# A layer's prompt residual, norm and h inside its last two expert units, the sample's 32 columns behind the last V sums

## The chip, the cores and the metric

The kernel runs on one core of one Trainium2 chip. The time is the device time of one execution in microseconds (us). The engines are TensorE (PE, with its weight loads as PEld), VectorE (DVE), ScalarE (ACT), GpSimd (POOL), and SyncE (SP), which only issues transfers. 16 DMA engines carry all transfers.

## The reference

One inference step of a two-layer decoder trunk, in float32, for 256 prompt tokens and a sample of 8 sequences with 4 tokens each (32 columns), so 288 token columns of 1024 channels. Each layer is a token mixer (a gated convolution in layer 0, RWKV-7 in layer 1) and then an expert mixer that looks up 16 of 16,384 experts for each token and head. The part that matters here, cut from the reference:

```python
x = x + gt_m[:, None, :] * y
h = modulate(rmsnorm(x, g_ffn[i]), sh_f, sc_f)
x = x + gt_f[:, None, :] * peer_ffn(h, ...)      # the end of a layer
...
# the next layer begins with
h = modulate(rmsnorm(x, g_mix[i]), sh_m, sc_m)
hs = jnp.concatenate([prev[:, None, :], h[:, :-1]], axis=1)
xx = hs - h                                      # token differences
xr, xw, xk, xv, xa, xg = [h + xx * mix[i] for i in range(6)]
# after the last layer
return rmsnorm(x, g_final), ...
```

Rmsnorm sums the squares of a token over its channels; no token needs another one, except in `xx`, where a prompt token needs the one before it.

## The kernel before, in words

Channels lie on the 128 partitions, in 8 chunks `c` (`DC`), and the 288 token columns in the free dimension: columns 0 to 255 are the prompt (`NP_TOK`), 256 to 287 the sample. `X` is the residual stream, `H` the modulated norm. The program is one instruction list per engine, written by hand; engines meet at semaphores, and each list runs in its own order. A result in PSUM is a `group` in one of 8 banks. Groups take banks in turn by the table `STAGES`; while the experts run, the stages named there rotate over banks 0 to 2 only, since banks 3 to 7 hold the regrouped indices and coefficients, the V sums and the rows of h. A group waits until its bank was freed by whoever read it last.

The expert mixer of a layer (`experts`) runs in 18 units (`UNITS`). A unit has 128 pairs of a token and a head; units 0 to 7 are prompt tokens 0 to 127, 8 to 15 prompt tokens 128 to 255, and units 16 and 17 are the sample. For each of its 16 choices `k`, POOL gathers one row of the U table and one of the V table for each partition (L1859, 512 KB a gather), through rings of 8 slots each. DVE multiplies a U row with h and sums it (`z_of`, L1438); ACT applies Gelu to the 16 sums (`gelu`, L1066); DVE and PE turn them into a matrix `ST` (`spread_coefs`, `regroup_coefs`, `place_coefs`, L1430); PE multiplies `ST` with the V rows into two PSUM banks (`v_sums`, L651, four calls `q` of 4 choices each, each call frees its 4 slots at its end). While unit u is summed on PE, DVE does the z of unit u+1. In POOL's list each V gather of unit u is followed by the U gather of unit u+1; unit 17's V gathers have none between them. ACT copies the V sums of a tile out after units 7, 15 and 17 (`expert_rows`, L1089, into `OACC`): the prompt's two tiles are copied out by the beginning of unit 16, the sample's after unit 17.

Then follows, in both layers, for all 288 columns: PE turns `OACC` back to channels (L700 for the prompt, L701 for the sample), DVE adds it to `X` with the gate (`residual`, L1283 to L1289, chunk by chunk), ACT squares the chunk (L1008), PE sums the squares with a matrix of ones (`norm`, L545), DVE scales (L1255), ACT takes the root (L1016), DVE the reciprocal (L1258). Behind layer 0 the modulated `H` comes next (DVE L1261 to L1268, ACT L1021), and `rwkv` begins: per chunk the token differences (L1530, L1531) and the first mixed input `XI0` (L1524), on which PE's first small projections wait (L720, three groups: the first on `XI0`, the second on `XI1`, the third on `BON`, each mixed by 8 instructions of L1524). Two tiles of the conditioning projection (`ada("ad9")`, L529 and L519) stand between norm and `rwkv` on PE. Behind layer 1 the final norm is multiplied out chunk by chunk (L1272) and SP writes `y` in four transfers (L487).

## Time and profile before

| what | value |
|---|---|
| median of 3 runs | 2279.63 us (2278.97 to 2281.64) |
| the profiled execution, its own time | 2280.28 us |
| its span in the profile | 2278.5 us |
| mean granted clock of TensorE | 0.816 of 2.4 GHz |
| busy: PE, DVE, ACT, POOL | 1610.5, 1327.5, 296.9, 1104.2 us |
| moved by DMA | 718.64 MB |

The span is what the profile covers; the execution's own time is 1.78 us longer. Busy times overlap and don't add up to the span. Experts of layer 0 run from about 300 us to 1026 us, those of layer 1 from about 1530 us to 2258 us.

### The profile page before, as it was taken

The numbers are of one execution on the slowest core, as the hardware profiler recorded it, in microseconds if no ns is written. First come the engines' busy times: TensorE is split into PE (matmuls) and PEld (weight loads), VectorE is DVE, ScalarE is ACT, GpSimd is POOL, SyncE is SP. The second block draws the span as 40 slices with busy tenths as digits, with TensorE's granted clock in tenths as the row PEclk, the third lists the DMA queues.
The fourth block names the chain that finished last, engine by engine and source line by source line (L and its number), as shares of the span: only waits on it lengthen the run. The fifth ranks groups of instructions, "written<-read, shape, count | busy, mean of one in ns | idle before, by whom it ended". The sixth has DMA issues, their size and how long they took to land.

```text
span 2278.5 us, 25997 instructions
## 1 busy us (share of the span) xinstructions
PE 1610.5 (71%) x9952; PEld 727.4 (32%) x9952; DVE 1327.5 (58%) x3302; ACT 296.9 (13%) x605; POOL 1104.2 (48%) x1218
## 2 busy tenths in 40 slices
PE   6998955556656666578999997895665566655656
PEld 3776721001100010115768895672101101010112
DVE  1033577667666666438355546377667666667643
ACT  3111110010100100004122220111010100100001
POOL 2000456777777777650000000056777777777772
PEclk9999988877777677679999997997667877678678
DMA  9664599999999999992341003479999999999995
GB/s 405 237 253 186 212 388 409 409 409 409 407 408 402 405 404 408 410 347 113 147 185 40 3 12 125 154 303 337 410 409 409 409 400 409 406 407 407 403 407 212
DMA packets 176379, 718.64 MB, mean 315 GB/s; under 512 B 19712, under 2 KB 20224, under 8 KB 169344
## 3 DMA queue, kind: packets, MB, share of 16 engines
q0 software_dynamic: 165888, 604.05, 67.2%
q1 hardware_dynamic: 8208, 106.78, 11.8%
q10 hardware_dynamic: 2160, 6.14, 0.7%
q8 instruction: 79, 1.29, 0.2%
q14 instruction: 44, 0.36, 0.0%
HBM read 712.99 MB, written 3.91 MB: 315 GB/s over the span
## 4 chain that ended last, share of the span: by engine, by line
PE 33%; DMA 32%; POOL 16%; DVE 10%; issue 8%; ACT 1%; DVEq 0%; POOLq 0%; SPq 0%; ACTq 0%
DMA ARENA<-in_peer_u,CURU 19%; PE ps L557 16%; POOL ARENA L1859 16%; DMA ARENA<-in_peer_v,CURV 12%; PE ps L651 5%; DVE ARENA L1438 3%; PE ps L811 3%; PE ps L529 2%; PE ps L840 1%; PE ps L519 1%; DMA W<-in_w_ada 1%; PE ps L848 1%; PE ps L545 1%; PE ps L729 1%; PE ps L720 0%
## 5 line engine op out<-in xcount | busy, mean ns | idle before, releaser
L651 PE MATMUL ps<-ARENA,ST 128*32 128x512 f32 x2304 | 849.2, 884 | 491.7 <-DMA ARENA<-in_peer_v,CURV 401.5
L1438 DVE SCALAR_TENSOR_TENSOR ARENA<-ARENA,ps 128x1024 f32<-128x1024 f32 x576 | 700.9, 1220 | 423.4 <-DMA ARENA<-in_peer_u,CURU 414.4
L1859 POOL DMA_INDIRECT ARENA<-in_peer_u,CURU x576 | 543.5, 944 | 576.7 <-DVE GX L1389 400.8
L1859 POOL DMA_INDIRECT ARENA<-in_peer_v,CURV x576 | 540.5, 938 | 252.9 <-issue 152.5
L651 PEld LDWEIGHTS ps<-ARENA,ST 128*32 128x32 f32 x2304 | 128.5, 133 | 1134.3 <-DMA ARENA<-in_peer_v,CURV 874.3
L557 PE MATMUL ps<-H,W 128*128 128x288 f32 x1024 | 260.9, 417 | 2.8 <-DVEq L1750 2.8
L557 PEld LDWEIGHTS ps<-H,W 128*128 128x128 f32 x1024 | 199.3, 196 | 60.9 <-issue 3.2
L1899 POOL MEMSET W<- 128x4128 f32 x1 | 3.5, 3537 | 312.3 <-PE ps L811 312.3
L1057 ACT ACTIVATE GX<-GX 128x16 f32<-128x16 f32 x36 | 7.8, 216 | 1089.5 <-DVE GX L1389 1089.5
L557 PE MATMUL ps<-ARENA,W 128*128 128x288 f32 x512 | 125.0, 407 | 0.0
L557 PEld LDWEIGHTS ps<-ARENA,W 128*128 128x128 f32 x512 | 97.4, 190 | 26.4
L811 PE MATMUL ps<-W 64*64 64x64 f32 (+1 forms) x2112 | 69.1, 225 | 10.0 <-DVEq L1229 9.8
L811 PEld LDWEIGHTS ps<-W 64*64 64x64 f32 (+1 forms) x2112 | 67.5, 141 | 11.4 <-DVEq L1229 11.1
L1247 DVE SCALAR_TENSOR_TENSOR GA<-ADA,PAR 128x72 f32<-128x72 f32 x4 | 0.9, 233 | 120.2 <-ACTq L1035 87.7
L592 PE MATMUL ps<-ARENA,CONS 128*32 128x16 f32 x288 | 10.4, 208 | 85.7 <-DVE ARENA L1426 85.7
L1283 DVE SCALAR_TENSOR_TENSOR X<-ps,ADA,X 128x256 f32<-128x256 f32 x32 | 15.5, 483 | 93.2 <-PE ps L701 50.4
L529 PE MATMUL ps<-W,CT 128*32 128x512 f32 x384 | 53.2, 690 | 17.4 <-ACT CT L972 10.2
L977 ACT ACTIVATE ARENA<-ps 128x288 f32<-128x288 f32 (+3 forms) x76 | 37.8, 518 | 127.3 <-PE ps L557 76.7
L592 PEld LDWEIGHTS ps<-ARENA,CONS 128*32 128x32 f32 x288 | 6.6, 123 | 130.4 <-DVE ARENA L1426 129.5
L1438 DVE DVE_READ_ACCUMULATOR ARENA<-ARENA,ps 128x1 f32 x576 | 47.7, 83 | 0.0
L1057 ACT ACT_TABLE_LOAD x32 | 41.1, 1283 | 30.6 <-DVE GX L1389 29.9
L977 ACT ACTIVATE W<-ps 128x512 f32<-128x512 f32 (+3 forms) x51 | 29.4, 577 | 115.4 <-PE ps L811 71.7
(249 smaller groups left out, 1431.8 us busy)
## 6 DMA issues: line engine op xcount, KB each, us to landing
W<-in_w_ada SPq DMA_DIRECT2D x24, 2048.0 KB, 10.9
W<-in_peer_wq SPq DMA_DIRECT2D x8, 2048.0 KB, 8.9
W<-in_conv_w_in SPq DMA_DIRECT2D x6, 2048.0 KB, 14.4
ARENA<-in_peer_u,CURU POOLq DMA_INDIRECT x576, 8.9
ARENA<-in_peer_v,CURV POOLq DMA_INDIRECT x576, 8.9
W<-in_conv_w_out SPq DMA_DIRECT2D x2, 2048.0 KB, 9.6
W<-in_rwkv_wk SPq DMA_DIRECT2D x2, 2048.0 KB, 9.7
W<-in_rwkv_wv SPq DMA_DIRECT2D x2, 2048.0 KB, 8.4
```

The costliest lines, as they stand in the source:

```text
L519: m = pe.matmul(o[:, m4 * NCOND:(m4 + 1) * NCOND], ADR[j % 2][:, m4 * P:(m4 + 1) * P], sel[:, 0:NCOND], start=True, stop=True)
L529: m = pe.matmul(o[QUAD * g:QUAD * (g + 1), :], CT[:, k, 0:QUAD], W[:, t % WRING, k, :], start=(k < 4), stop=(k >= 4))
L545: m = pe.matmul(o[:, 0:TOK], ones[:], SQ[:, c, :], start=(c == 0), stop=(c == DC - 1))
L557: m = pe.matmul(o[:, 0:TOK], W[:, t % WRING, k, (m0 % 4) * P:(m0 % 4 + 1) * P], rhs[:, k, :], start=(k == 0), stop=(k == DC - 1))
L651: m = pe.matmul(ps[QUAD * j:QUAD * (j + 1), ACC_BANK + i, :], ST[:, k, :], RVV[:, v_slot(k), i * 512:(i + 1) * 512], start=(lu % 8 == 0 an ...
L729: done(pe.matmul(o[:, 0:TOK], L2[0:n, i, c * P:(c + 1) * P], LM[0:n, i, :], start=True, stop=True))
L811: m = pe.matmul(o[r, j * nb:(j + 1) * nb], left[r, j, :], right[r, j, :], start=True, stop=True)
L840: m = pe.matmul(o[rows, h % 8 * HS:h % 8 * HS + HS], left(h), right(h), start=first and h == 8 * q, stop=False, skip_group_check=True)
L977: act.activation(dst, src(o), func, **kw).then_inc(free, 1)
L1057: act.activation(GX[:], GX[:], ACT.Exp).then_inc(s_gexp, 1)
L1438: v.scalar_tensor_tensor(RU[:, k % RING, :], RU[:, k % RING, :], 1.0, HROW, ALU.mult, ALU.mult, accum_out=ZB[:, u % 2, k:k + 1]).then_inc( ...
L1859: pool.indirect_dma_start(ring[:, slot, :], None, tab, bass.IndirectOffsetOnAxis(ap=idx, axis=0)).then_inc(landed[slot], 16)
```

## The change

The prompt's columns and the sample's are treated apart at the end of each layer. In unit 16, PE turns the prompt's sums back in pieces of 3, 3 and 2 chunks between the calls of `v_sums`, DVE adds chunk after chunk to `X` behind the z of choices 6, 7, 8, 10, 11, 12, 14 and 15 (`RES_AT`), and ACT squares them (into `SQP`, a place of its own). In unit 17, PE sums the prompt's squares between the first and the second call of `v_sums`, and root, reciprocal and `H` of the prompt follow; behind layer 0 also the token differences. The sample's residual, norm and h stand behind the last V sums, in single instructions over all 8 chunks. The products of `ad9` move from behind the norm to between the sample's residual and its norm on PE. `y` becomes two outputs: the prompt's part goes out from `H` in four transfers, the sample's (`ys`, from `SMP`) in one.

```diff
+RES_AT = (6, 7, 8, 10, 11, 12, 14, 15)
...
 @block.sync
             for c in range(0, DC, 2):
                 sp.wait_ge(s_hf, c + 2)
-                sp.dma_start(out["y"][:, c:c + 2, :], H[:, c:c + 2, :]).then_inc(s_out, 16)
-            sp.wait_ge(s_out, 16 * (DC // 2))
+                sp.dma_start(out["y"][:, c:c + 2, :], H[:, c:c + 2, 0:NP_TOK]).then_inc(s_out, 16)
+            sp.wait_ge(s_hf, DC + 1)
+            sp.dma_start(out["ys"], SMP).then_inc(s_out, 16)
+            sp.wait_ge(s_out, 16 * (DC // 2 + 1))
...
 @block.tensor, experts(layer)
+                def prompt_residual(cs):
+                    for c in cs:
+                        o = group(f"res{layer}", c)
+                        for i in range(2):
+                            m = pe.matmul(o[:, i * P:(i + 1) * P], OACC[:, i, c * P:(c + 1) * P], ident[:], start=True, stop=True)
+                        done(m)
+                def prompt_norm():
+                    o = group(f"nrp{layer}", 0)
+                    for c in range(DC):
+                        pe.wait_ge(s_sq, DC * (2 * layer + 2) + c + 1)
+                        m = pe.matmul(o[:, 0:NP_TOK], ones[:], SQP[:, c, :], start=(c == 0), stop=(c == DC - 1))
+                    done(m)
...
                         v_sums(lu, 0)
+                        if lu == UNITS - 2:
+                            prompt_residual(range(0, 3))
+                        if lu == UNITS - 1:
+                            prompt_norm()
                         v_sums(lu, 1)
                     if lu + 1 < UNITS:
                         regroup_indices(u + 1)
+                    if lu == UNITS - 2:
+                        prompt_residual(range(3, 6))
                     v_sums(lu, 2)
+                    if lu == UNITS - 2:
+                        prompt_residual(range(6, 8))
                     v_sums(lu, 3)
                 pe.wait_ge(acc_free, 2 * 3 * (layer + 1))
-                for c in range(DC):
-                    o = group(f"res{layer}", c)
-                    for i in range(2):
-                        pe.matmul(o[:, i * P:(i + 1) * P], OACC[:, i, c * P:(c + 1) * P], ident[:], start=True, stop=True)
-                    m = pe.matmul(o[:, NP_TOK:TOK], OACC[:, 2, c * P:(c + 1) * P], sel[:], start=True, stop=True)
-                    done(m)
+                o = group(f"rss{layer}", 0)
+                for c in range(DC):
+                    m = pe.matmul(o[:, c * NS_TOK:(c + 1) * NS_TOK], OACC[:, 2, c * P:(c + 1) * P], sel[:], start=True, stop=True)
+                done(m)
+                if layer == 0:
+                    ada_products("ad9", 0)
+                    ada_products("ad9", 1)
+                pe.wait_ge(s_sqs, layer + 1)
+                o = group(f"nrs{layer}", 0)
+                for c in range(DC):
+                    m = pe.matmul(o[:, 0:NS_TOK], ones[:], SQS[:, c, :], start=(c == 0), stop=(c == DC - 1))
+                done(m)
...
 @block.scalar, experts(layer), in the loop over lu
+                    if lu == UNITS - 2:
+                        for c in range(DC):
+                            act.wait_ge(s_xready, DC * (2 * layer + 2) + c + 1)
+                            act.activation(SQP[:, c, :], X[:, c, 0:NP_TOK], ACT.Square).then_inc(s_sq, 1)
+                    if lu == UNITS - 1:
+                        root_and_h(2 * layer + 2, NP_TOK)
...
                 expert_rows(UNITS - 1)
+                act.wait_ge(s_xs, layer + 1)
+                act.activation(SQS, X[:, :, NP_TOK:TOK], ACT.Square).then_inc(s_sqs, 1)
+                if layer == 0:
+                    copy("ad9", 0, ADR[0])
+                    copy("ad9", 1, ADR[1])
+                act.wait_ge(s_mss, layer + 1)
+                act.activation(rms[:, NP_TOK:TOK], rms[:, NP_TOK:TOK], ACT.Sqrt).then_inc(s_rmss, 1)
...
 @block.vector
+            def sample_norm(layer):
+                o, free = take(f"rss{layer}", 0)
+                V.do(v.tensor_tensor(SMP..., o[:, 0:DC * NS_TOK]..., per_step(gate_of(2 * layer + 1)), ALU.mult))
+                free_bank(free)
+                V.chain(v.tensor_tensor(X[:, :, NP_TOK:TOK], X[:, :, NP_TOK:TOK], SMP, ALU.add))
+                v.sem_inc(s_xs, 1)
+                o, free = take(f"nrs{layer}", 0)
+                V.do(v.tensor_scalar(rms[:, NP_TOK:TOK], o[:, 0:NS_TOK], 1.0 / D, EPS, ALU.mult, ALU.add), s_mss)
+                ...
+                V.chain(v.reciprocal(rstd[:, NP_TOK:TOK], rms[:, NP_TOK:TOK]))
+                if layer == 0:
+                    sample_h(2)
+                else:
+                    ...
...
                         z_of(u + 1, k)
+                        if lu == UNITS - 2 and k in RES_AT:
+                            prompt_residual(RES_AT.index(k))
...
             experts(0)
-            gains("ad8", (2,))
-            norm(2)
+            prompt_differences()
+            sample_norm(0)
             rwkv()
```

How the lists change is shown at two places. The first is PE's list in units 16 and 17 of layer 0. In `L651`/`L662` eight rows of matmuls are one call of `v_sums`; `CONS` marks the regrouping of indices (L582, L593) and coefficients (L592, L603), `ident` the turning back, `ones` the sum of squares. Before:

```order
L592 MATMUL ps<-ARENA,CONS 32x16 x4
L651 MATMUL ps<-ARENA,ST 32x512 x16
L582 MATMUL ps<-ARENA,CONS 32x16 x4
L651 MATMUL ps<-ARENA,ST 32x512 x16
L592 MATMUL ps<-ARENA,CONS 32x16 x4
L651 MATMUL ps<-ARENA,ST 32x512 x32
L700 MATMUL ps<-ident,ARENA 128x128 x2
L701 MATMUL ps<-sel,ARENA 128x32
```

And now, from the first call of unit 16 to the last of unit 17:

```order
L662 MATMUL ps<-ARENA,ST 32x512 x8
L699 MATMUL ps<-ident,ARENA 128x128 x6
L662 MATMUL ps<-ARENA,ST 32x512 x8
L593 MATMUL ps<-ARENA,CONS 32x16 x4
L699 MATMUL ps<-ident,ARENA 128x128 x6
L662 MATMUL ps<-ARENA,ST 32x512 x8
L699 MATMUL ps<-ident,ARENA 128x128 x4
L662 MATMUL ps<-ARENA,ST 32x512 x8
L603 MATMUL ps<-ARENA,CONS 32x16 x4
L662 MATMUL ps<-ARENA,ST 32x512 x8
L707 MATMUL ps<-ARENA,ones 128x256 x8
L662 MATMUL ps<-ARENA,ST 32x512 x24
```

The 16 turning matmuls of the prompt moved in front of the last six calls of `v_sums`, in three pieces, and the 8 sums of squares in front of the last three. On ACT at the same place, before (the copy of the prompt's second tile, Gelu of unit 17, the copy of the sample's tile, then squares and root):

```order
L1089 ACTIVATE ARENA<-ps 128x512 x2
L1064 ACTIVATE warm<-ident 128x1
L1066 ACTIVATE GL<-ZB 128x16
L1089 ACTIVATE ARENA<-ps 128x512 x2
L1008 ACTIVATE ARENA<-X 128x288 x8
L1016 ACT_TABLE_LOAD
L1016 ACTIVATE rms<-rms 128x288
```

And now:

```order
L1128 ACTIVATE ARENA<-ps 128x512 x2
L1148 ACTIVATE ARENA<-X 128x256 x8
L1103 ACTIVATE warm<-ident 128x1
L1105 ACTIVATE GL<-ZB 128x16
L1056 ACT_TABLE_LOAD
L1056 ACTIVATE rms<-rms 128x256
L1060 ACTIVATE H<-ARENA,ADA,GA 128x256 x8
L1128 ACTIVATE ARENA<-ps 128x512 x2
L1157 ACTIVATE ARENA<-X 128x256
L1017 ACTIVATE scr<-ps 128x512
L1017 ACTIVATE ST<-ps 128x512
L1162 ACTIVATE rms<-rms 128x32
```

The prompt's eight squares stand ahead of the Gelu of unit 17, and root and `H` ahead of the last copy. The second place is DVE's list behind the last V sums of layer 0. Before, from the last chunk of the residual on:

```order
L1289 TENSOR_TENSOR X<-X,tmpS 128x32
L1247 SCALAR_TENSOR_TENSOR GA<-ADA,PAR 128x72
L1255 TENSOR_SCALAR rms<-ps 128x288
L1258 RECIPROCAL rstd<-rms 128x288
L1261 TENSOR_TENSOR ARENA<-X,rstd 128x8x32
L1263 TENSOR_TENSOR ARENA<-X,rstd 128x256
L1264 TENSOR_TENSOR ARENA<-ARENA,GA 128x8x32
L1265 TENSOR_TENSOR H<-ARENA,ADA 128x8x32
L1268 TENSOR_TENSOR ARENA<-X,rstd 128x256 x7
L1516 COPY TOKM<-TOKM 32x8
L1520 TENSOR_TENSOR ARENA<-H 128x8x8x3
L1521 TENSOR_TENSOR ARENA<-CT,H 128x8x8
```

And now, from the last token difference of the prompt on:

```order
L1609 TENSOR_SCALAR ARENA<-H 128x1
L1335 TENSOR_TENSOR ARENA<-ps,ADA 128x256
L1338 TENSOR_TENSOR X<-X,ARENA 128x8x32
L1341 TENSOR_SCALAR rms<-ps 128x32
L1344 RECIPROCAL rstd<-rms 128x32
L1297 TENSOR_TENSOR ARENA<-X,rstd 128x8x32
L1301 TENSOR_TENSOR ARENA<-ARENA,GA 128x8x32
L1302 TENSOR_TENSOR H<-ARENA,ADA 128x8x32
L1613 COPY TOKM<-TOKM 32x8
L1617 TENSOR_TENSOR ARENA<-H 128x8x8x3
L1618 TENSOR_TENSOR ARENA<-CT,H 128x8x8
L1621 SCALAR_TENSOR_TENSOR ARENA<-ARENA,PAR,H 128x288 x32
```

Everything from L1335 on waits for the last V sums; what stands ahead of it (residual, norm, `H` and differences of the prompt) doesn't. The 32 mixing instructions of L1621 now follow each other without differences between them.

## Rows read from the trace of the kernel before

**Rows 1.** The page: its first line, and ACT's DMA queue (packets, MB, share).

```profile
span 2278.5 us, 25997 instructions
...
q10 hardware_dynamic: 2160, 6.14, 0.7%
```

**Rows 2.** Windows: length, busy of PE, PEld, DVE, ACT, POOL; PEclk, DMA share, GB/s.

```profile
2192.00:2232.00 40.00, 25.59 (x78) 4.20 (x79) 19.81 (x35) 0.37 (x2) 25.79 (x28) 0.65 1.02 405
2234.00:2246.00 12.00, 8.64 (x34) 1.59 (x34) 0.69 (x1) 0.00 (x0) 7.50 (x8) 0.99 0.80 272
2246.00:2254.00 8.00, 6.54 (x20) 0.93 (x18) 0.00 (x0) 0.00 (x0) 3.75 (x4) 1.00 0.96 354
```

**Rows 3.** Timeline of units 16 and 17 of layer 1: start, length, instruction, idle before.

```profile
2230.32 3.62 PE L651 MATMUL ps<-ARENA,ST 128*32 128x512 f32 x10 [0.62 <-DMA ARENA<-in_peer_v,CURV]
...
2232.85 0.22 ACT L1066 ACTIVATE GL<-ZB 128x16 f32<-128x16 f32 x1 [40.48 <-DVE ARENA L1438]
...
2236.57 3.05 PE L651 MATMUL ps<-ARENA,ST 128*32 128x512 f32 x12 [0.19 <-DMA ARENA<-in_peer_v,CURV]
...
2243.98 2.68 PE L651 MATMUL ps<-ARENA,ST 128*32 128x512 f32 x12 [1.02 <-DMA ARENA<-in_peer_v,CURV]
...
2246.16 0.94 POOL L1859 DMA_INDIRECT ARENA<-in_peer_v,CURV  x1 [2.31 <-PE ps L651]
...
2249.89 0.94 POOL L1859 DMA_INDIRECT ARENA<-in_peer_v,CURV  x1 [0.31 <-issue]
```

**Rows 4.** Timeline of layer 1 behind the last V sums.

```profile
2257.69 1.08 ACT L1089 ACTIVATE ARENA<-ps 128x512 f32<-128x512 f32 x2 [24.62 <-PE ps L651]
...
2272.45 3.52 DVE L1272 SCALAR_TENSOR_TENSOR H<-X,PAR,rstd 128x288 f32<-128x288 f32 x8
2273.43 2.91 SPq L487 DMA_DIRECT2D out_y<-H  x4
```

**Rows 5.** Timeline of layer 0 behind the last V sums.

```profile
1024.51 1.90 PE L651 MATMUL ps<-ARENA,ST 128*32 128x512 f32 x10 [0.20 <-DMA ARENA<-in_peer_v,CURV]
...
1026.45 1.09 ACT L1089 ACTIVATE ARENA<-ps 128x512 f32<-128x512 f32 x2 [25.21 <-PE ps L651]
...
1028.28 0.69 PE L700 MATMUL ps<-ident,ARENA 128*128 128x128 f32 x4
1028.49 0.48 DVE L1283 SCALAR_TENSOR_TENSOR X<-ps,ADA,X 128x256 f32<-128x256 f32 x1 [25.44 <-PE ps L701]
...
1032.97 3.16 PE L545 MATMUL ps<-ARENA,ones 128*128 128x288 f32 x12
...
1038.15 3.64 PE L529 MATMUL ps<-W,CT 128*32 128x512 f32 x32
...
1039.31 1.95 DVE L1258 RECIPROCAL rstd<-rms 128x288 f32<-128x288 f32 x1 [0.51 <-ACT rms L1016]
...
1041.72 1.06 PE L519 MATMUL ps<-sel,scr 128*128 128x9 f32 x8
...
1042.09 0.42 DVE L1264 TENSOR_TENSOR ARENA<-ARENA,GA 128x256 f32<-128x256 f32 x1
...
1042.55 0.42 DVE L1265 TENSOR_TENSOR H<-ARENA,ADA 128x256 f32<-128x256 f32 x1
...
1045.59 0.16 DVE L1516 COPY TOKM<-TOKM 32x8 f32<-32x8 f32 x1
...
1046.75 0.52 DVE L1524 SCALAR_TENSOR_TENSOR ARENA<-ARENA,PAR,H 128x288 f32<-128x288 f32 x1
...
1055.07 11.53 DVE L1524 SCALAR_TENSOR_TENSOR ARENA<-ARENA,PAR,H 128x288 f32<-128x288 f32 x25
...
1059.37 9.86 PE L720 MATMUL ps<-ARENA,W 128*64 128x288 f32 x32 [2.97 <-DVEq L1540]
```

**Rows 6.** Timeline of a unit in layer 0: DVE with two SBUF inputs, POOL beside it.

```profile
700.64 0.76 DVE L1379 TENSOR_TENSOR ARENA<-ARENA 128x256 f32<-128x256 f32 x2
...
700.90 0.97 POOL L1859 DMA_INDIRECT ARENA<-in_peer_u,CURU  x1 [0.30 <-DVE ARENA L1438]
```

More of the change, by code:

```diff
@@ new lines, in norm, with prompt_norm @@
+                for c in range(1, DC):
+                    V.do(v.tensor_tensor(HN[:, c, 0:NP_TOK], X[:, c, 0:NP_TOK], rstd[:, 0:NP_TOK], ALU.mult), s_hn)
+                V.sync()
+            def prompt_norm(layer):
+                o, free = take(f"nrp{layer}", 0)
+                V.do(v.tensor_scalar(rms[:, 0:NP_TOK], o[:, 0:NP_TOK], 1.0 / D, EPS, ALU.mult, ALU.add), s_ms)
+                free_bank(free)
+                v.wait_ge(s_rms, 2 * layer + 3)
+                V.chain(v.reciprocal(rstd[:, 0:NP_TOK], rms[:, 0:NP_TOK]))
+                for c in range(DC):
+                    if layer == 0:
+                        V.do(v.tensor_tensor(HN[:, c, 0:NP_TOK], X[:, c, 0:NP_TOK], rstd[:, 0:NP_TOK], ALU.mult), s_hn)
+                    else:
+                        V.do(v.scalar_tensor_tensor(H[:, c, 0:NP_TOK], X[:, c, 0:NP_TOK], col("g_final", c), rstd[:, 0:NP_TOK],
+                                                    ALU.mult, ALU.mult), s_hf)
@@ L1476, in unit @@
                         place_coefs(u)
+                        prompt_norm(layer)
                         return
+                    if lu == UNITS - 2 and layer == 0:
+                        gains("ad8", (2,))
                     if lu == 0:
@@ L1501, in unit, with prompt_residual @@
                         pass
+                def prompt_residual(c):
+                    o, free = take(f"res{layer}", c)
+                    V.do(v.scalar_tensor_tensor(X[:, c, 0:NP_TOK], o[:, 0:NP_TOK], gate_of(2 * layer + 1)[:, c, 0:1], X[:, c, 0:NP_TOK],
+                                                ALU.mult, ALU.add))
+                    free_bank(free)
+                    v.sem_inc(s_xready, 1)
                 def ends(u):
@@ L1508, in experts, with prompt_differences @@
                     unit(lu)
-                residual(lambda c: (f"res{layer}", c), 2 * layer + 1)
             def by_chunk(f):
                 return f[:, :, 0:NP_TOK].rearrange("p c (q t) -> p c q t", t=CHUNK)
+            def prompt_differences():
+                for c in range(DC):
+                    v.wait_ge(s_hp, 2 * DC + c + 1)
+                    V.do(v.tensor_tensor(XX[:, c, 1:NP_TOK], H[:, c, 0:NP_TOK - 1], H[:, c, 1:NP_TOK], ALU.subtract))
+                    V.do(v.tensor_scalar(XX[:, c, 0:1], H[:, c, 0:1], -1.0, None, ALU.mult))
             def rwkv():
```

115 lines of the change are left out of this document (59 added, 56 removed).

## The prediction

> **What bounds the kernel now.** I read the windows by stage first, then the timeline at the end of each layer, then the chain of waits. While the experts run, DMA is the bound: in the unit before the last of layer 1 the engines' DMA share is 1.02 at 405 GB/s, and PE, DVE and POOL each have idle time (PE 25.59 of 40 us busy at a mean clock of 0.65, DVE 19.81) [rows 2]. Work put on PE or DVE there costs nothing as long as the slots come free in time. At the end of a layer it is the other way round. The last V sums of layer 0 end at 1026.41, those of layer 1 just before ACT's copy at 2257.69; from there no gather is left, and a single file of PE, DVE and ACT steps carries the time: 20.8 us to the end of the span behind layer 1 (2278.5 - 2257.69), and 32.96 us behind layer 0 until PE starts the second small projection at 1059.37, having waited 2.97 us for DVE [rows 1, 4, 5]. From then on PE has work, so what comes earlier there brings all of rwkv earlier. These two stretches are what the change shortens. The reader should see in the rows that all but the first steps of them are prompt work on 256 columns, whose sums were complete a unit earlier.
>
> **Layer 0, now.** I rebuild the stretch from the end of the last V sums, step by step. ACT's copy, with the gap before it: 1.13 [rows 5]. The sample's eight turning matmuls: they load 128 columns of weights and stream few, like the eight-record row of the conditioning turn (1.06); eight matmuls are sixteen records, 2.1 [rows 5]. The products of `ad9` now stand here: 3.64 [rows 5]. Beside them DVE does gate and add (chained, 0.46 from start to start) and ACT the square, some 1.4 in all, hidden. Then the sample's eight sums of squares, again 2.1. Sum so far with a handover of 0.05: 9.0. Scale, root and reciprocal of 32 columns: no row shows them; the 32-partition copy takes 0.16 and the 288-column reciprocal 1.95, so the three lie between 0.5 and about 3. They are nearer the short row, and with handovers I take 0.9. Three chained multiplications and additions for the sample's h at 0.46: 1.4. The copy of `TOKM` and the sample's differences: 0.7 (from 1045.59 to the first mix at 1046.75 is 1.16, of which some 0.45 is the first prompt difference) [rows 5]. Eight mixes into `XI0`, each waited for: before, they came every 1.19 (1046.75 to 1055.07 for seven) with a difference between; unwaited ones come every 0.46 (11.53 for 25). Both are bounds, 3.7 and 9.5; without the differences I take 0.62 each, 5.0. Eight mixes into `XI1` at 0.46, 3.7, and 0.15 to PE. Together 20.8 instead of 32.96: **12.2 us less**. If PE's first group, at half clock, falls behind DVE (32 records take 9.86, so sixteen at twice that 9.9 instead of 5.0), it ends 1.1 behind the second mix: inside the range. The rest of rwkv shifts as a whole; its first weights follow `ad9`'s products, which end earlier too.
>
> **Layer 1, now.** Copy 1.08, handover 0.1, sample's turning 2.1, gate and add 0.9, square with its handovers 0.5, sums 2.1, scale, root and reciprocal 0.9, two multiplications 0.9, and what lies behind the last DVE instruction, which ended at 2275.97, 2.53 [rows 1, 4, 5]. Sum 11.1 instead of 20.8: **9.7 us less**. That last term may be a little shorter, since 128 KB leave instead of 288.
>
> **What the moved work costs where it goes.** Unit 16 on PE: eight chunks of two matmuls, 0.69 each at full clock [rows 5], 5.5 us, 11 at half clock; PE has 14.4 idle there [rows 2], and each of the three pieces stands ahead of V rows that land at the gathers' pace. I cost it at nothing; without idle time it would cost up to 11. On DVE eight residuals of 0.48 [rows 5] between z's: per choice DVE is busy 1.24 of 2.5 [rows 2], so they fit. ACT's squares stand ahead of the Gelu of unit 17, and the eighth waits for the residual behind the last z: residual 0.48, square about 0.45, two more handovers and the table-warming step come to 1.3 before a Gelu that ran at 2232.85 [rows 3]. What is late next is `ST` and the first V sums of unit 17; but those finish on the fourth V row, which lands at 2236.57, by when the delayed `ST` is there. Nothing again, at most 1.3.
>
> The tight place is the prompt's sum of squares, behind the first call of unit 17. It is 16 records; 12 records of 288 columns took 3.16 [rows 5], so 16 of 256 take 3.75. PE has from 2239.6 (end of the row at 2236.57) to 2243.98, when the eighth V row lands [rows 3]: 4.4, from which the early sums of two choices take about 0.9. That comes out 0.3 late at worst, nothing at best, since the row's end already holds sums of the next choice; I take nothing. POOL's last four V gathers, from 2246.16, had waited 2.31 for this very call [rows 3], so each us too many here is a us on the end. The prompt's root, reciprocal and `H` then lie beside 14 us of V sums, with some 7 to spare.
>
> **The transfers of y.** The prompt's part now leaves while the last V gathers come in: four transfers of 256 KB, 1.05 MB, from about 2246. In 2246 to 2254 the DMA engines moved 354 GB/s against 405 in the units [rows 2], so 8 us have 0.41 MB to spare, and the other 0.64 MB takes 1.6 us from the gathers. Lower bound 0, if writes run beside reads. Upper bound by the nearest row for small packets: ACT's queue spent 0.7% of the span on 2160 packets, 0.118 us on one engine for each 2.8 KB; at that price 1024 packets of 1 KB need 7.6 us, less 1.0 of spare, 6.5 [rows 1]. Bytes decided in every other queue, so **I take 1.6 us more**. The Trainium skill ("DMA: Bandwidth & Descriptors", section on issuing engines) says that transfers from SP and POOL run on the same 16 engines and interleave; by that the lower bound falls away, and the sum stays as it is.
>
> DVE's new work in those 8 us reads two SBUF operands beside POOL's gathers. In the trace a gather that fell on two such DVE instructions took 0.97, against 0.94 at 2246.16 [rows 3, 6]: 0.03, and the sum has nothing for it. If POOL stood still instead, the eight multiplications of the prompt (3.52 for 288 columns [rows 4], so 3.1 for 256) would come on the last gathers; that is the third rival. The Trainium skill ("GPSIMD Engine Reference", Specifications) says that POOL shares its SBUF interfaces with VectorE and contends with instructions of two SBUF inputs. That rule would speak against this change; the row shows next to nothing of it.
>
> **Sum.** 12.2 + 9.7 - 1.6 = 20.3 us less than the profiled execution's 2280.28: **2260.0 us**. The median before is 0.65 lower than that execution, which is inside the range. What a measurement can tell from no change is 0.2%, 4.6 us.
>
> **Rivals.**
> 1. *The prompt's sum of squares runs late*, because PE comes to it at half clock. Mean clock was 0.99 over 2234 to 2246 and 0.65 in the unit before [rows 2]; the delayed `ST` puts a longer pause between the two. Then 7.5 + 1.8 against 4.4: 4.9 us for each layer, 2265 if in one, **2269.8** in both. Chance 0.13.
> 2. *The change does what it says behind layer 1 only*, since something other than DVE sets the pace of rwkv's beginning (PE's clock, or a weight tile). Against it: PE's 2.97 of waiting for DVE [rows 5]. Time 2280.28 - 9.7 + 1.6 = **2272.2**. Chance 0.05.
> 3. *POOL's last gathers are held by DVE*, as above: 3.1 us in each layer, **2266.2**. Chance 0.06.
> 4. *Slower: PE holds the gathers in unit 16.* PE's list is in order: the fourth chunk waits for a bank that DVE frees behind choice 6, the sixth behind choice 8, and all V sums behind them wait too. Up to 3.4 us (14.4 idle less 11 at half clock) it costs nothing; beyond, V slots come free late, and with DMA full every us counts. It decides from 3.4 + 10.1 us of holding in each layer on, and at 12.5 beyond the idle time in each gives **2285**. The U gathers behind choice 8 need only slots of the first call, already summed, so I see no such cycle. Chance 0.04.
>
> **How the numbers follow.** Forecast 0.70, with its own range of 2256 (y free, mixes at 0.46, short small steps) to 2264.9 (y by packets); 0.02 for a gain that ends within 0.2%. The range for 8 in 10 reaches from 2255.5 to 2269, over most of the first and all of the third rival. Faster by over 0.2%: 0.70 + 0.13 + 0.05 + 0.06 = 0.94; within 0.2%: 0.02; slower: 0.04.
>
> **What the changed profile would show.** Right: ACT's last copy starts within 2 us of where it did in layer 0 (1026.45) and, in layer 1, 12 us earlier plus y's delay; from there 11 us to the end, and PE's second small projection 21 us behind the copy's start. The eight residuals lie between z's with DVE's U waits shorter. POOL's wait ahead of the last four gathers stays near 2.3. Wrong: that wait grown by several us (first rival), gathers longer than 1 us beside DVE (third), last V row landing more than 3 us later relative to its issue (y by packets), or PE idle in unit 16 on DVE with the DMA share under 0.95 (fourth).

## The result and the profile after

In a first set of four executions the changed kernel took 2260.45 us (median; 2257.51 to 2263.21) against 2279.45 of the kernel before: ratio 0.9909, 95% interval 0.9889 to 0.993. Six more executions in a later set had a median of 2264.55 (2257.34 to 2271.46), ratio 0.9934, 0.9916 to 0.9952. It is faster by 15 to 19 us; 2260.0 was predicted. The execution profiled first took 2263.02, 17.26 less than that of before, where the sum had 20.3. Its page begins so:

```profile
span 2261.3 us, 26051 instructions
```

The timeline of layer 0 behind the last V sums answers to [rows 5] (start, length, instruction, and in brackets the idle time before and what ended it):

```profile
1026.15 1.09 ACT L1128 ACTIVATE ARENA<-ps 128x512 f32<-128x512 f32 x2 [6.38 <-PE ps L662]
1027.29 1.97 PE L734 MATMUL ps<-sel,ARENA 128*128 128x32 f32 x16 [1.18 <-ACT ARENA L1128]
1029.19 5.33 PE L524 MATMUL ps<-W,CT 128*32 128x512 f32 x32
...
1034.45 1.97 PE L742 MATMUL ps<-ARENA,ones 128*128 128x32 f32 x16
...
1039.60 16.18 DVE L1621 SCALAR_TENSOR_TENSOR ARENA<-ARENA,PAR,H 128x288 f32<-128x288 f32 x32
1040.32 7.02 PE L761 MATMUL ps<-ARENA,W 128*64 128x288 f32 x16 [2.13 <-DVEq L1628]
...
1048.56 8.17 PE L761 MATMUL ps<-ARENA,W 128*64 128x288 f32 x32 [1.22 <-DVEq L1633]
...
1052.58 3.69 PEld L761 LDWEIGHTS ps<-ARENA,W 128*128 128x128 f32 x16 [0.44 <-DVEq L1633]
...
1056.66 0.51 PE L770 MATMUL ps<-W 64*128 64x288 f32 x1
```

ACT's copy starts where it did (1026.45 before). From it to the second small projection it is 22.41 us, not 32.92; the 32 mixes follow each other every 0.51. The expansion behind the small projections (L770) began at 1069.16 before, so it comes 12.5 us earlier. Before, the weights of the third small projection and the expansion stood here:

```profile
1065.08 3.69 PEld L720 LDWEIGHTS ps<-ARENA,W 128*128 128x128 f32 x16 [0.44 <-issue]
...
1069.16 2.20 PE L729 MATMUL ps<-W 64*128 64x288 f32 x8
```

The timeline of the last unit of layer 1 answers to [rows 3, 4]:

```profile
2218.55 1.90 PE L662 MATMUL ps<-ARENA,ST 128*32 128x512 f32 x10 [1.51 <-DMA ARENA<-in_peer_v,CURV]
...
2220.96 0.08 DVE L1516 DVE_READ_ACCUMULATOR ARENA<-ARENA,ps 128x1 f32 x1
2220.96 0.48 DVE L1589 SCALAR_TENSOR_TENSOR X<-ps,ADA,X 128x256 f32<-128x256 f32 x1
2221.63 0.42 ACT L1148 ACTIVATE ARENA<-X 128x256 f32<-128x256 f32 x1 [2.15 <-DVEq L1592]
...
2222.04 0.20 ACT L1105 ACTIVATE GL<-ZB 128x16 f32<-128x16 f32 x1
...
2223.70 4.25 PE L662 MATMUL ps<-ARENA,ST 128*32 128x512 f32 x16 [0.81 <-DVE ST L1508]
...
2227.88 3.72 PE L707 MATMUL ps<-ARENA,ones 128*128 128x256 f32 x16
2228.22 0.94 POOL L1952 DMA_INDIRECT ARENA<-in_peer_v,CURV  x1 [2.83 <-PE ps L662]
...
2231.53 2.76 PE L662 MATMUL ps<-ARENA,ST 128*32 128x512 f32 x18
...
2233.76 0.94 POOL L1952 DMA_INDIRECT ARENA<-in_peer_v,CURV  x1 [0.87 <-PE ps L662]
...
2235.24 2.75 SPq L492 DMA_DIRECT2D out_y<-H  x4
...
2237.58 0.93 POOL L1952 DMA_INDIRECT ARENA<-in_peer_v,CURV  x1 [0.30 <-issue]
...
2245.65 0.20 PEld L662 LDWEIGHTS ps<-ARENA,ST 128*32 128x32 f32 x8 [1.47 <-DMA ARENA<-in_peer_v,CURV]
...
2248.64 1.09 ACT L1128 ACTIVATE ARENA<-ps 128x512 f32<-128x512 f32 x2 [16.12 <-PE ps L662]
2249.77 2.34 PE L734 MATMUL ps<-sel,ARENA 128*128 128x32 f32 x16 [1.18 <-ACT ARENA L1128]
...
2253.71 3.62 PE L742 MATMUL ps<-ARENA,ones 128*128 128x32 f32 x16 [1.59 <-ACT ARENA L1157]
2257.37 0.19 DVE L1341 TENSOR_SCALAR rms<-ps 128x32 f32<-128x32 f32 x1 [4.22 <-PE ps L742]
```

The eighth residual and its square stand between the last product and the Gelu, which starts 1.00 us behind the product's end (2221.04) instead of 0.03. The last gather is issued at 2237.58 and its row is summed from 2245.65 on: 8.07 us, where it was 5.86 ([rows 3]: 2249.89; its row was summed from 2255.75 on). Before, the last product and these sums stood so:

```profile
2232.74 0.08 DVE L1438 DVE_READ_ACCUMULATOR ARENA<-ARENA,ps 128x1 f32 x1
...
2255.75 1.91 PE L651 MATMUL ps<-ARENA,ST 128*32 128x512 f32 x10 [0.17 <-DMA ARENA<-in_peer_v,CURV]
```

The windows of the same stretches answer to [rows 2] (length, busy time of PE, PEld, DVE, ACT, POOL, PE's granted clock, DMA share, GB/s):

```profile
2190.00:2215.00 25.00, 16.57 (x77) 6.18 (x76) 13.93 (x26) 2.50 (x6) 18.20 (x21) 0.93 1.02 408
...
2224.00:2228.00 4.00, 4.00 (x17) 0.86 (x12) 0.00 (x0) 0.00 (x0) 1.09 (x2) 0.59 0.94 329
...
2236.00:2244.00 8.00, 5.04 (x17) 0.79 (x16) 1.59 (x5) 0.00 (x0) 1.90 (x3) 1.00 1.00 352
2238.00:2244.00 6.00, 3.71 (x14) 0.65 (x14) 0.00 (x0) 0.00 (x0) 0.51 (x1) 1.00 1.01 375
2244.00:2249.00 5.00, 4.56 (x12) 0.69 (x12) 0.00 (x0) 0.36 (x1) 0.00 (x0) 0.66 0.33 122
2249.00:2255.00 6.00, 3.63 (x22) 3.50 (x23) 0.85 (x2) 1.14 (x3) 0.00 (x0) 0.68 0.00 0
2255.00:2261.00 6.00, 2.33 (x11) 2.19 (x11) 1.39 (x4) 0.23 (x1) 0.00 (x0) 0.50 0.06 22
```

DMA stays full in unit 16. PE falls to its lower level (1.2 GHz, here half clock) in the first call of unit 17 and in the tail, each time behind pauses; before, the first call and the last sums ran at 0.99 and 1.00.

The 17.2 us by which the span is shorter add up from four places. The end of the last product of layer 1 comes 11.78 earlier (it was 2232.82). The last gather, counted from there, is issued 0.53 earlier (16.54, it was 17.07). Its row takes 2.21 longer and the last sums 1.05 longer (2.99 to the copy, it was 1.94). From ACT's copy to the end it is 12.66, not 20.81: 8.15 less. 11.78 + 0.53 - 2.21 - 1.05 + 8.15 = 17.2.

### The profile page after: what moved, and what is told of

Read it like the earlier page. It is cut to its first block, busy times and chain, and to the rows that moved or that the text cites. A ratio compares the mean times of both kernels' runs of the same rounds, so it can differ in the third digit from the quotient of the medians.

```text
span 2261.3 us, 26051 instructions
## 1 busy us (share of the span) xinstructions
PE 1600.7 (71%) x9984; PEld 732.7 (32%) x9984; DVE 1324.5 (59%) x3280; ACT 297.9 (13%) x609; POOL 1104.1 (49%) x1218
## 2 busy tenths in 40 slices
DMA packets 177035, 718.64 MB, mean 318 GB/s; under 512 B 19728, under 2 KB 21392, under 8 KB 170000
## 3 DMA queue, kind: packets, MB, share of 16 engines
q0 software_dynamic: 165888, 604.05, 67.7%
q10 hardware_dynamic: 2160, 6.14, 0.7%
## 4 chain that ended last, share of the span: by engine, by line
PE 34%; DMA 32%; POOL 16%; DVE 9%; issue 8%; ACT 1%; DVEq 0%; POOLq 0%; SPq 0%; ACTq 0%
DMA ARENA<-in_peer_u,CURU 20%; PE ps L568 17%; POOL ARENA L1952 16%; DMA ARENA<-in_peer_v,CURV 11%; PE ps L662 5%; DVE ARENA L1516 3%; PE ps L852 3%; PE ps L524 2%; PE ps L881 1%; PE ps L534 1%; DMA W<-in_w_ada 1%; PE ps L889 1%; PE ps L770 1%; PE ps L556 1%; PE ps L946 0%
## 5 line engine op out<-in xcount | busy, mean ns | idle before, releaser
L662 PE MATMUL ps<-ARENA,ST 128*32 128x512 f32 x2304 | 835.9, 887 | 484.9 <-DMA ARENA<-in_peer_v,CURV 394.8
L662 PEld LDWEIGHTS ps<-ARENA,ST 128*32 128x32 f32 x2304 | 127.1, 133 | 1107.2 <-DMA ARENA<-in_peer_v,CURV 841.1
L603 PE MATMUL ps<-ARENA,CONS 128*32 128x16 f32 x288 | 10.2, 209 | 92.8 <-DVE ARENA L1504 92.8
L852 PEld LDWEIGHTS ps<-W 64*64 64x64 f32 (+1 forms) x2112 | 67.7, 140 | 11.3 <-DVEq L1272 10.8
L524 PE MATMUL ps<-W,CT 128*32 128x512 f32 x384 | 53.4, 692 | 17.2 <-ACT CT L1012 10.2
L603 PEld LDWEIGHTS ps<-ARENA,CONS 128*32 128x32 f32 x288 | 6.4, 124 | 135.3 <-DVE ARENA L1504 134.5
```

What stands on the lines that cost most here:

```text
L524: m = pe.matmul(o[QUAD * g:QUAD * (g + 1), :], CT[:, k, 0:QUAD], W[:, t % WRING, k, :], start=(k < 4), stop=(k >= 4))
L662: m = pe.matmul(ps[QUAD * j:QUAD * (j + 1), ACC_BANK + i, :], ST[:, k, :], RVV[:, v_slot(k), i * 512:(i + 1) * 512], start=(lu % 8 == 0 an ...
L852: m = pe.matmul(o[r, j * nb:(j + 1) * nb], left[r, j, :], right[r, j, :], start=True, stop=True)
```

## The experiments

The theory: both serial stretches became shorter by the steps that the prediction summed; what is missing was taken by y's writes and by PE at half clock behind pauses. Rivals: the late last rows have another cause; the late Gelu or the prompt's sum of squares holds the gathers; layer 1's part is worth nothing.

One set of runs tells times apart to about 0.15% (3.5 us), and most single edits are smaller. So the stretches of each profiled execution stand here together, with the median of its runs. A: last product of layer 0 to ACT's copy. B: that copy to the expansion (L770). C: last product of layer 1 to ACT's copy. D: issue of the last gather to its row's sums (a dash where a fill or a merged row hides it). E: that copy to the span's end.

| kernel | A | B | C | D | E | median, ratio to before |
|---|---|---|---|---|---|---|
| before | 25.46 | 42.71 | 24.87 | 5.86 | 20.81 | 2279.45 |
| changed | 24.65 | 30.51 | 27.60 | 8.07 | 12.66 | 2260.45, 0.9909 |
| changed, again | 25.22 | 32.13 | 27.96 | 8.54 | 12.24 | 2264.55, 0.9934 |
| y late | 24.81 | 32.12 | 25.45 | 5.79 | 12.31 | 2258.75, 0.9906 |
| fill in the tail | 25.74 | 28.81 | 28.93 | - | 10.98 | 2260.91, 0.9925 |
| layer 0 only | 24.05 | 30.44 | 24.02 | 5.78 | 20.87 | 2265.2, 0.9939 |
| ad9 late | 24.35 | 28.56 | 27.54 | 8.09 | 12.23 | 2261.46, 0.9924 |
| Gelu first | 23.28 | 30.51 | 26.69 | 8.37 | 12.29 | 2258.67, 0.9903 |
| fill at the start | 24.51 | 32.13 | 27.58 | - | 12.31 | 2260.86, 0.991 |
| norm twice | 27.90 | 30.47 | 29.34 | - | 12.80 | 2267.69, 0.9939 |
| y packed | 25.01 | 30.44 | 27.96 | 8.59 | 12.06 | 2260.96, 0.9912 |
| y late, Gelu first | 22.96 | 28.83 | 25.10 | 5.83 | 12.27 | 2260.14, 0.9913 |
| all edits | 23.04 | 28.64 | 26.08 | 5.57 | 12.26 | 2255.92, 0.9894 |
| all, fill between rows | 25.35 | 28.64 | 25.42 | - | 10.61 | 2256.43, 0.989 |

**The changed kernel again.**

> The changed kernel itself once more, so that the others can be set against it on one chip. It had 2257.5 to 2263.2 in four executions. If that spread belongs to the chip that was used, the five here lie closer together, within about 2 us; if it belongs to the kernel (short stretches whose clock comes out one way or the other), they spread by some 5 us again, while the kernel before stays within 3 us.

It spreads by 14 us within one set. The kernel before, which was expected to stay within 3, spread by 7.8 (2275.08 to 2282.9 in eleven executions), so part of this spread is not the change's. The profiled execution was one of the long ones (span 2269.3, 8.0 more than the first). Its stretches A, C and E are within 0.6 of the first; B is 1.6 longer (the turning took 2.50 and `ad9`'s products 6.42, not 1.97 and 5.33). At the expansion it is 10.4 ahead of the kernel before (1058.79), at the last product of layer 1 only 3.7 (2229.10). Most of the difference lies between, in rwkv, which the change does not touch beyond its start. Here is the same place of PE's timeline, first of the first execution, then of this one (`ad10`'s products, turning, projection):

```profile
1149.80 1.92 PE L524 MATMUL ps<-W,CT 128*32 128x512 f32 x16
...
1153.46 31.29 PE L568 MATMUL ps<-ARENA,W 128*128 128x288 f32 x128
```

```profile
1152.81 3.64 PE L524 MATMUL ps<-W,CT 128*32 128x512 f32 x16
...
1159.82 34.14 PE L568 MATMUL ps<-ARENA,W 128*128 128x288 f32 x128
```

The same 16 records (8 matmuls) take 1.92 or 3.64 us, and products, turning and projection together 34.88 or 41.08. The granted clock from 1149 to 1160 us was 1.00 in the first execution and 0.50 in this one. That is 6.2 us of time which no step of this change sets. What decides between the two stays open.

**The transfers of y behind the last V sums.**

```diff
+            sp.wait_ge(acc_free, 2 * 3 * 2)
             for c in range(0, DC, 2):
                 sp.wait_ge(s_hf, c + 2)
```

> One wait added on SP: the four transfers of the prompt's y start behind ACT's copies of the last V sums, when no gather is left. Theory A (the writes take engine time from the last gathers): the last V row lands about 5.9 us after its issue as before the change, not 8.07; the last wave of sums is released 2.2 us earlier; 2.2 us less, up to 5 less if the shorter pauses also keep PE at full clock for the last sums. Rival (the writes ride in spare time, and the late rows come from something else, such as the gathers' own bunching): the last row still takes about 8 us and the time stays within 1 us. Second rival: the transfers, now late, end last: 0 to 2 us more.

The timeline at its end:

```profile
2239.26 0.94 POOL L1953 DMA_INDIRECT ARENA<-in_peer_v,CURV  x1 [0.31 <-issue]
...
2245.05 1.91 PE L663 MATMUL ps<-ARENA,ST 128*32 128x512 f32 x10 [0.20 <-DMA ARENA<-in_peer_v,CURV]
2246.99 1.09 ACT L1129 ACTIVATE ARENA<-ps 128x512 f32<-128x512 f32 x2 [15.21 <-PE ps L663]
2248.10 2.03 SPq L493 DMA_DIRECT2D out_y<-H  x4
```

Without writes beside it the last row takes 5.79 us again. The table bears this out over all runs: where D can be read, it is 8.07 to 8.59 in the five executions whose writes go beside the last gathers, and 5.57 to 5.86 in the five without. C is 2.15 and 2.5 shorter than in the two executions of the changed kernel, and E does not grow: the transfers are covered by the sample's steps. Theory A is shown, both rivals fall. That the last sums run at full clock here (1.91) is not due to it: they took 1.94 or 1.95 also in four of the five executions with the writes, and 2.99 only in the first. The times (2258.75 against 2260.45 and 2264.55) point the same way without settling it.

**y in packets of 2 KB.**

```diff
-out["y"][:, c:c + 2, :], H[:, c:c + 2, 0:NP_TOK])
+out["y"][:, c:c + 2, :], SQP[:, c:c + 2, :])
...
-v.scalar_tensor_tensor(H[:, c, 0:NP_TOK], X[:, c, 0:NP_TOK], ...
+v.scalar_tensor_tensor(SQP[:, c, :], X[:, c, 0:NP_TOK], ...
```

> The final multiplication writes the prompt's part without gaps between its chunks (into the place of its squares), so that y's four transfers carry the same 1.05 MB in packets of 2 KB instead of 1 KB, at the same moment as in the changed kernel. If bytes decide what they take from the gathers, the last V row still lands 8.1 to 8.6 us after its issue and nothing changes; if packets decide, half of the 2.2 to 2.7 us goes: 6.9 to 7.2 us, and the time is 1.2 us less.

The timeline shows the last gather and the sums of its row:

```profile
2237.91 0.93 POOL L1952 DMA_INDIRECT ARENA<-in_peer_v,CURV  x1 [0.31 <-issue]
...
2246.50 1.90 PE L662 MATMUL ps<-ARENA,ST 128*32 128x512 f32 x10 [0.21 <-DMA ARENA<-in_peer_v,CURV]
```

The page counts 512 packets fewer (176523, 177035 in the changed kernel), and the last row still takes 8.59. At these two sizes the number of packets makes no difference.

**Fill in the tail.**

```diff
+                def fill(o, n):
+                    for _ in range(n):
+                        pe.matmul(o[:, 0:P], ones[:], ident[:], start=True, stop=True)
...
+                o = group(f"rss{layer}", 0)
+                v_sums(UNITS - 1, 3, lambda: fill(o, 1))
+                fill(o, 3)
                 pe.wait_ge(acc_free, 2 * 3 * (layer + 1))
...
                 o = group(f"nrs{layer}", 0)
+                if layer == 1:
+                    fill(o, 4)
+                pe.wait_ge(s_sqs, layer + 1)
```

> Matmuls of ones and the identity whose results are overwritten: one ahead of each of the last four V rows of a layer, three while ACT copies the last sums, and in layer 1 four between the sample's turning and its sums of squares, at places where PE would stand still. Theory B (the tail of layer 1 is long because PE has fallen to half clock in these pauses): the last wave, the turning and the sums come out at full clock, about 1.0, 0.2 and 1.5 us shorter, so 2.7 us less in layer 1, and up to 1.7 less in layer 0 where the conditioning products took 5.33 instead of 3.64. Rival (the clock does not come back so fast, or the fill itself stands in the way): the sums still take about 3.6 us and the time is the same or up to 2 us more.

`v_sums` calls its last argument ahead of the wait for each row. E is 10.98: turning 1.97 and the sums 2.29, near what was expected. B is 1.7 to 3.3 shorter, with `ad9`'s products at 3.64; they came out so once without any fill too (y late and Gelu first, B 28.83). But the last rows were summed later in both layers (A 25.74, C 28.93), and the time is unchanged within its spread. Whether the fill between the rows holds them is not shown.

**Layer 1 as before.** PE, ACT and DVE do residual, norm, final multiplication and y of layer 1 in the old order; layer 0 is the changed one. Each new step of the last two units gets the condition `layer == 0`, as here:

```diff
-                        if lu == UNITS - 2 and k in RES_AT:
+                        if lu == UNITS - 2 and layer == 0 and k in RES_AT:
...
+                if layer == 1:
+                    squares(4)
+                    root_and_h(4)
+                    return
```

> Layer 1 is set back to the order before the change (residual, norm, final multiplication and y of all columns behind the last V sums); layer 0 stays changed. If the gain of layer 0 is kept whole through rwkv and layer 1, as the shift of 11.8 us at the end of layer 1's last choice says, the time is 2279.5 - 12 = 2267.5, and the change of layer 1 alone is worth the other 6 to 7 us, less than the 9.7 - 1.6 that were summed. If part of layer 0's gain is given back in layer 1 (the second rival's opposite), it is above 2270; if layer 1's part costs and layer 0 carries all, it is near 2260.

14.3 us less than before, 2 more than layer 0 was expected to give; its last product of layer 1 ended at 2218.61, 14.2 earlier than before. Of that, 11.4 are there at the expansion (1057.73); the other 2.8 came between there and the last product, where the change has no step. C, D and E are near those of before (C 0.85 shorter). From the last product to the end it is 44.89 us (before 45.68), in the changed kernel 40.26 and 40.20, so layer 1's part is worth 4.6 to 5.5 in the trace, less than the 6 to 7 expected here and the 9.7 - 1.6 of the sum. The times, 2265.2 against 2260.45 and 2264.55, do not resolve it.

**ad9's products behind the sample's sums.**

```diff
-("rss0", 1), ("ad9", 2), ("nrs0", 1)
+("rss0", 1), ("nrs0", 1), ("ad9", 2)
```

with PE's products and ACT's two copies moved accordingly.

> In layer 0 the conditioning products of ad9 stand behind the sample's sums of squares on PE, and ACT's two copies of them behind the root. The sums then start when the square is done, about 3.6 us earlier; the products run beside DVE's small steps and the first mixes. If DVE sets when rwkv's small projections can run (as the wait of 1.22 us for DVE ahead of the second one says), the second projection starts 1.5 to 3.5 us earlier and the time falls by as much. If PE then sets it (first projection of 8 us at half clock behind the products and the turning, which now follow them without a cover), the gain is under 1 us, or up to 1 us is lost.

The timeline of PE there:

```profile
1030.87 3.62 PE L739 MATMUL ps<-ARENA,ones 128*128 128x32 f32 x16 [1.59 <-ACT ARENA L1157]
1034.42 6.12 PE L524 MATMUL ps<-W,CT 128*32 128x512 f32 x32
...
1042.36 4.09 PE L761 MATMUL ps<-ARENA,W 128*64 128x288 f32 x16
...
1046.63 8.17 PE L761 MATMUL ps<-ARENA,W 128*64 128x288 f32 x32 [0.17 <-DVEq L1633]
```

The sums start 3.6 earlier but run at half clock behind a pause of 1.59; PE hardly waits for DVE any more (0.17), and B is 1.95 to 3.6 shorter. The gain is there in the trace, and PE now sets it; the time, 2261.46 against 2260.45 and 2264.55, does not show it.

**The Gelu of the last unit first.**

```diff
-RES_AT = (6, 7, 8, 10, 11, 12, 14, 15)
+RES_AT = (6, 7, 8, 10, 11, 12, 13, 14)
```

> The eight residuals stand behind choices 6, 7, 8, 10, 11, 12, 13, 14 instead of ending behind 15: the Gelu of the last unit no longer waits for the eighth square, so it and the first V sums of that unit come about 1.0 us earlier in each layer. Theory C (the late start costs, since the fifth V gather waits 2.83 us for those sums): up to 1 us less in each layer, 2 in all; more, up to 4 in all, if the shorter pause also leaves PE at full clock. Rival, as the prediction had it (the delay is hidden): within 1 us.

The Gelu starts 0.04 behind the last product. The gather which the expectation calls the fifth is the ninth of unit 17's sixteen (2228.22 in the timeline above); the first of the last four is the thirteenth (2233.76).

In layer 0 theory C holds. The last gather was issued 15.34 behind the product, where it was 17.01 and 17.05 in the changed kernel; A falls by 1.4 to 1.9, and it is 22.96 and 23.04 in the first two runs of the combinations below, against 24.05 to 25.22 in the six with the late Gelu and nothing else new in that stretch. In layer 1 it is not shown. The last gather was issued at 16.37 (16.54 and 17.47), the 0.9 that C gains over the first execution is less than the 1.04 by which its last sums ran shorter (1.95, not 2.99), and on top of y late the same edit took only 0.35 off C.

The time, 0.9903 (0.989 to 0.9915), lies below the second set of the changed kernel, and inside the interval of the first.

**Fill at the start of the last unit.**

```diff
                     if lu == UNITS - 1:
+                        on = group(f"nrp{layer}", 0)
+                        fill(on, 5)
...
                     regroup_coefs(u)
+                    between()
```

`between` is `fill(on, 2)` in the last unit, and nothing in the others.

> Seven matmuls of ones and the identity, whose results are overwritten, on PE in the pause between the last V sums of the unit before and the first ones of the last unit, in each layer. Theory D (the first call of the last unit runs at half clock, 4.25 us, because of that pause, and holds the fifth V gather): the call takes about 2.2 us, the wait of 2.83 ahead of that gather falls to about 0.8, the last gathers follow up to 2 us earlier in each layer, 2 to 4 us less in all. Rival (the clock stays at half anyway, or the later wait of POOL for the second call takes over): within 1 us.

The timeline of layer 1:

```profile
2227.16 2.21 PE L663 MATMUL ps<-ARENA,ST 128*32 128x512 f32 x16 [0.17 <-DVE ST L1516]
...
2237.54 1.09 POOL L1960 DMA_INDIRECT ARENA<-in_peer_v,CURV  x1 [2.78 <-PE ps L663]
```

In layer 1 the first call indeed takes 2.21 us and the ninth gather waits no longer, but the fill held the call back by 0.8, and the thirteenth gather, which waited 0.87, now waits 2.78. C is 27.58: no gain. The rival was right here: POOL's second wait takes over. In layer 0 it did not take over: the call took 3.06 instead of 4.72, the thirteenth gather waited 0.86 as before, and the last gather was issued 15.35 behind the product, not 17.01. A is 24.51 all the same, since the last row was summed 7.22 us after its issue and not 5.70. What held that row stays open.

**The prompt's sum of squares twice.**

```diff
-                    for c in range(DC):
+                    for c in 2 * tuple(range(DC)):
```

> The prompt's sum of squares is done twice (16 records more, 3.7 us in each layer; the result is the same). If it has the slack that the prediction gave it (4.4 us window, POOL's wait ahead of the last four gathers no longer than before), part of the 3.7 is hidden and the time grows by under 3 us in all. If it stands on the path already, as POOL's wait of 0.87 for the second call says, nearly all of it shows: 3.7 in each layer, 6 to 7.5 us more, and POOL's wait ahead of the last four gathers grows to about 4.5.

A grows by 2.7 to 3.2, C by 1.4 to 1.7, the time by some 4.6 over the middle of the ten executions of the changed kernel (2263.1); its ratio, 0.9939, is not told apart from the 0.9934 of their second set. POOL's wait ahead of the last four gathers in layer 0, which was 0.86:

```profile
1020.11 0.94 POOL L1952 DMA_INDIRECT ARENA<-in_peer_v,CURV  x1 [4.32 <-PE ps L662]
```

Between the two expectations: of 3.7 us about 2 are hidden in layer 1 and under 1 in layer 0. There is a little slack, and no more.

**Combinations.** First y late and Gelu first; then also ad9 late and the fill behind the last V sums and ahead of layer 1's sums; then also the fill between rows.

> The two small edits together: y's transfers behind the last V sums, and the residuals ending behind choice 14. From the end of the last choice's product to ACT's copy in layer 1: 27.60 in the changed kernel, less 2.3 for the writes, less about 1 for the earlier Gelu: 24.3; layer 0 from 24.65 to about 23.5. About 4.5 us less than the changed kernel, whose ten executions so far have a median of 2263: 2258.5. If the two gains are the same time counted twice (POOL's last gathers wait for the same sums), it is near 2260.5 and the layer 1 stretch near 25.4.

> The same two, ad9's products behind the sample's sums, and the fill of ones and identity only behind the last V sums (three) and ahead of layer 1's sums of squares (four), none between V rows. Expected in the trace: layer 0 from ACT's copy to the second small projection 20.5 or less (22.4 to 24.0 in the changed kernel); layer 1 from ACT's copy to the end 11.0 (12.7); from the last product to the copy as in the run before. With the 4.5 of that run, 2.5 and 1.5 more: 2254.5. If the fill keeps ACT's copy or the turning waiting, the second stretch stays at 12 and the time is near 2257.

> The run of all edits with one fill more: one matmul of ones and identity ahead of each of the last four V rows of a layer, as in the first run with fill, where the sums of squares behind layer 1 came out at 2.29 us; with the fill only behind the last V sums they stayed at 3.62. If the work ahead of them in the pauses between rows is what keeps the clock, layer 1 takes 11.0 from ACT's copy to the end, 1.3 less than 12.26, and the time is near 2254.5. If it was chance, it takes 12.2 again and the time is 2255 to 2257.

The first pair: A and C are 1.7 to 2.9 shorter (22.96 and 25.10; 23.5 and 24.3 were expected). In layer 1 that is nearer to the 25.4 of the expectation's rival, by which the two gains are in part the same time. Its time (2255.24 to 2264.49) spreads as widely as the changed kernel's. In the second run C is longer again, 26.08, with the last gather issued 18.57 behind the product; that stays open. The tail's fill did not help there; this is its timeline, with that of the third below it:

```profile
2243.89 1.75 PE L698 MATMUL ps<-ident,ones 128*128 128x128 f32 x8
...
2245.65 3.62 PE L748 MATMUL ps<-ARENA,ones 128*128 128x32 f32 x16
```

```profile
2251.64 1.14 PE L699 MATMUL ps<-ident,ones 128*128 128x128 f32 x8
...
2253.39 1.97 PE L751 MATMUL ps<-ARENA,ones 128*128 128x32 f32 x16 [0.62 <-ACT ARENA L1169]
```

With work also in the pauses between the last rows the sums take 1.97 and E is 10.61, what the prediction had summed as 11.1. The nine executions of the two last kernels took 2253.07 to 2261.05, the ten of the changed kernel 2257.34 to 2271.46. Against the kernel before they are 0.9894 (0.9873 to 0.9914) and 0.989 (0.9872 to 0.9908); that is clear of the second set of the changed kernel (0.9916 to 0.9952), and inside the interval of the first (0.9889 to 0.993). Against the middle of all ten it is some 7 us. The fill between rows makes no difference in time that these runs can tell: E is 1.65 and C 0.7 shorter, A 2.3 longer.

## Why the prediction was right, point by point

- **The two parts.** A and B together were 68.17 before, and 54.49 to 57.35 in the five executions whose layer 0 is that of the change (changed kernel twice, y late, layer 0 only, y packed): 10.8 to 13.7 less, 12.3 in the mean. C and E together were 45.68, and 39.77 to 40.26 in the four whose layer 1 is that of the change (changed kernel twice, ad9 late, y packed): 5.4 to 5.9 less, where 9.7 - 1.6 = 8.1 was forecast. Layer 0 was sized right, layer 1 too high by 2.2 to 2.7.
- **Layer 0, 12.2.** In the result 12.5 at the expansion, 11.8 at the end of layer 1's last product. Two sizes inside were off and made up for each other, which is luck. `ad9`'s products took 5.33, partly at half clock, not 3.64, so the second small projection started 10.5 and not 12.2 earlier. From there to the expansion it is 8.10, where it was 9.79. All of that lies in the second projection itself: 4.02 until the third one's weights load (1048.56 to 1052.58), 5.71 before (1059.37 to 1065.08). Before, the granted clock was 0.50 in the middle of it (1061 to 1063.5); now it is 1.00 throughout. Where the products did run at 3.64 (y late and Gelu first), the second projection stood 20.73 behind the copy, as summed (20.8).
- **Layer 1, 9.7.** 8.15. Scale, root and reciprocal took 0.87 (0.9 taken); the sums of squares 3.62 instead of 2.1, at half clock, and the turning 2.34 instead of 2.1. That 8 small matmuls (16 records) behind a wait run at full clock was the wrong step. In layer 0, right behind `ad9`'s products, the same sums took 1.97; behind the wait of 1.59 in layer 1 they took 3.44 to 3.62 in all nine executions without fill there. With fill between the last rows too, the stretch was 10.61 and 10.98.
- **Moved work in units 16 and 17 at nothing.** Right for unit 16: DMA share 1.02 at 408 GB/s, so the fourth rival falls. That the last sums of unit 16 took 1.90 in the first execution, not the 3.62 of [rows 3], and so released POOL earlier, is chance: with y late and y packed they took 3.62 again. Wrong for the Gelu: at most 1.3 was the bound, nothing was taken, and moving it forward took 0.8 to 1.9 off A; for layer 1 the price is not shown.
- **The prompt's sum of squares.** It took 3.72 (3.75 summed), at full clock, and POOL's wait behind it was 0.87, not longer than the 2.31 before. So the first rival, priced at 4.9 a layer, falls. But the 4.4 us of room were not there: the first V sums ran at half clock (4.25), with a wait of 2.83 for the ninth gather, and the second call began right behind the sum of squares (2231.53), not when its row landed. Doubled, it showed 1.4 to 3.2 of its 3.7. In all the last gather was issued 16.54 behind the product in the first execution and 17.47 in the second, 17.07 before.
- **y, 1.6.** 2.2 to 2.7. The mechanism was right: the engines were full (share 1.00 from 2236 to 2244), and half the packets changed nothing. The ceiling was not: with the writes the full engines moved 352 GB/s in those 8 us, not 405, so the 0.41 MB to spare was not there; before, the 354 GB/s of that stretch already stood at a share of 0.96 [rows 2]. At 352 the 1.05 MB alone would take 3.0 us, an estimate, above what was measured. The upper bound was no price of packets: ACT's 6.14 MB at 0.7% are 8.8 MB for each percent, the gathers' 604.05 MB at 67.2% on the same page 9.0. The Trainium skill ("DMA: Bandwidth & Descriptors", section on issuing engines) has SP's and POOL's transfers interleave on the same 16 engines; 8.07 against 5.79 agrees. The last sums cost another 1.05 by half clock in the first execution, which no term had, and nothing in the other four with such writes.
- **POOL beside DVE, third rival.** Two of the last gathers of layer 0 took 1.03 and 1.09 instead of 0.94, one of layer 1 1.03: under 0.3 a layer, not 3.1 (in the other runs single ones took up to 1.28). The Trainium skill ("GPSIMD Engine Reference", Specifications) warns of this contention; it is there, and small.
- **Only layer 1 gains, second rival.** Falls: layer 0 alone gave 14.3.

The shortfall of 3.1 against the sum is layer 0's 0.4, y's 0.6, the last sums' 1.05 and the tail's 1.55, less 0.5 for the earlier gathers. That 2260.0 is so near the first median is luck: two of its four executions lie near 2257.7 and two near 2263.1, and the middle of all ten is 2263.1, some 16 us less than before. Executions of the changed kernel differ by several us in rwkv's clock.

## What to carry to other kernels

When serial stages are emptied of work, their remaining pieces are short matmul bursts behind waits: price them at both clocks, and look for the pause ahead of each: here the sums behind a wait of 1.59 us ran at the lower one, the same sums right behind other matmuls in layer 0 at the higher. A transfer that is moved beside the gathers which bound a stage costs about its bytes at the rate that the full engines move with it beside; if it has cover later, hold it back until the last gather has landed. An edit that is worth less than a kernel's spread is judged by its own stretch of the trace.
